# Adding the last two experts' rows by one-hot products on TensorE instead of through DRAM

**Trace summary.** How to read it: one execution, slowest core, us unless ns; L and a number is a source line. 1 busy time by engine, 2 the same in 40 slices (tenths; PEclk the granted TensorE clock), 3 DMA queues, 4 the chain that set the end, 5 groups by cost and what they waited for, 6 DMA issues and landing times.

```text
span 507.9 us, 7298 instructions
## 1 busy us (share of the span) xinstructions
PE 461.1 (91%) x2322; PEld 350.3 (69%) x2322; DVE 343.6 (68%) x727; ACT 279.4 (55%) x550; POOL 106.0 (21%) x153
## 2 busy tenths in 40 slices
PE   7799999999999999999999988999999999999200
PEld 7776677777767667868778857777777777777100
DVE  3848474757565746649615777986986985987086
ACT  4525454545454568747511533876875875875142
POOL 3020000000000001011000005055545655563311
PEclk9999999999999999999999979999999999999855
DMA  8159121212121210000004492999999899720354
GB/s 286 41 177 372 44 83 41 83 41 83 41 83 41 83 43 9 33 2 0 2 0 178 169 355 94 395 425 422 413 414 368 348 386 390 304 99 20 121 246 165
DMA packets 17475, 87.59 MB, mean 172 GB/s; under 512 B 5631, under 2 KB 5759, under 8 KB 12720
## 3 DMA queue, kind: packets, MB, share of 16 engines
q1 hardware_dynamic: 12416, 79.27, 40.3%
q0 software_dynamic: 5040, 8.08, 4.3%
HBM read 85.04 MB, written 12.58 MB: 192 GB/s over the span
## 4 chain that ended last, share of the span: by engine, by line
PE 76%; DVE 11%; issue 4%; DMA 4%; ACT 3%; SPq 0%; DVEq 0%; ACTq 0%; POOL 0%; POOLq 0%
PE bank L529 23%; PE bank L794 4%; PE bank L799 4%; PE bank L801 4%; PE bank L800 4%; PE bank L555 3%; PE bank L653 3%; PE bank L654 3%; PE bank L655 3%; PE bank L566 3%; PE bank L821 3%; PE bank L576 3%; PE bank L825 3%; PE bank L823 3%; DVE x_rows L1572 2%
## 5 line engine op out<-in xcount | busy, mean ns | idle before, releaser
L913 ACT ACTIVATE attn<-attn,neg_max 128x128 f32<-128x128 f32 (+3 forms) x48 | 26.6, 557 | 54.4 <-DVE neg_max L1217 54.4
L529 PE MATMUL bank<-hT_high,w_qv_high 128*128 128x512 f32 x128 | 52.3, 409 | 1.1 <-DVE hT_low L1184 0.6
L529 PE MATMUL bank<-hT_low,w_qv_high 128*128 128x512 f32 x128 | 50.1, 392 | 0.0
L529 PE MATMUL bank<-hT_high,w_qv_low 128*128 128x512 f32 x128 | 49.9, 390 | 0.0
L1507 DVE TENSOR_TENSOR set_low<-set,gu_high 128x1024 fp32r<-128x1024 f32 x36 | 43.0, 1220 | 3.1 <-issue 1.4
L454 POOL TENSOR_SCALAR_AFFINE_SELECT wide<-wide 128x128 f32<-128x128 f32 x8 | 4.0, 515 | 184.6 <-ACT wide L984 184.6
L1057 ACT ACTIVATE gu_high<-set 128x1024 fp32r<-128x1024 f32 x36 | 37.1, 1063 | 5.3 <-issue 3.1
L799 PE MATMUL bank<-gu_high,xT_high 128*128 128x512 f32 x96 | 39.0, 407 | 0.0
L800 PE MATMUL bank<-gu_high,xT_low 128*128 128x512 f32 x96 | 37.6, 391 | 0.0
L479 POOL COPY scatter_at<-slot_to 128x1 int32 x16 | 18.7, 1169 | 69.8 <-DVE wide L1531 69.8
L1217 DVE CUSTOM_DVE_ANT_0 attn<-bank,attn 128x128 f32<-128x128 f32 (+3 forms) x48 | 21.9, 487 | 16.2 <-issue 15.6
(11 more groups left out here) (251 smaller groups left out, 1195.8 us busy)
## 6 DMA issues: line engine op xcount, KB each, us to landing
set<-w_expert SPq DMA_DIRECT2D x12, 2048.0 KB, 18.6
w_raw<-w_qkv SPq DMA_DIRECT2D x24, 512.0 KB, 3.5
set<-w_expert SPq DMA_DIRECT2D x12, 1024.0 KB, 19.7
attn<-w_expert SPq DMA_DIRECT2D x4, 2048.0 KB, 19.1
mixer_w<-w_out SPq DMA_DIRECT2D x1, 4096.0 KB, 14.4
attn<-w_expert SPq DMA_DIRECT2D x4, 1024.0 KB, 13.5
set<-y_dram SPq DMA_DIRECT2D x4, 1024.0 KB, 7.8
x_rows<-x SPq DMA_DIRECT2D x4, 512.0 KB, 6.0
```

The costliest lines, as they stand in the source:

```text
L529: mm = pe.matmul(dst[:, :], w_split[w][of_w][:, c, :], hT[of_h][:, c, :], start=(c + k == 0), stop=(c == KC - 1 and k == 2))
L913: act.activation(prob[:, u % 4, 0:w], prob[:, u % 4, 0:w], ACT.Exp, bias=neg_max[:, u:u + 1], scale=-1.0, accum_out=den[:, u:u + 1]).then_ ...
```

**Starting point.**

| what | value |
|---|---|
| time, median of 3 runs (range) | 509.2 us (509.02 to 509.22) |
| the profiled execution | 510.16 us, span 507.9 us |
| busy share of the span: TensorE / VectorE / ScalarE / GpSimd | 91% / 68% / 55% / 21% |
| mean granted TensorE clock | 0.965 |
| fp32r product, 128x512, step from one to the next in the last expert (chain of waits) | 0.23 us |
| VectorE tensor-tensor, 128x1024 (L1507) | 1.22 us |
| VectorE scalar-tensor-tensor with a PSUM input, 128x512 (L1286) | 0.75 us |
| ScalarE copy from PSUM, 128x512 (L1086) | 0.59 us |
| ScalarE square with sum, 128x1024 (L1124) | 1.06 us |

**Computes.**

```python
def hierarchical_moe(h, ...):
    # g_w, g_idx: top-1 group; e_w, e_idx: top-2 experts inside it
    combine = g_onehot[..., None] * within[:, :, None, :]
    y = zeros
    for g in range(N_GROUPS):
        gate = einsum('bsd,edf->bsef', h, w_gate[g])
        up = einsum('bsd,edf->bsef', h, w_up[g])
        act = silu(gate) * up * combine[:, :, g, :, None]
        y = y + einsum('bsef,efd->bsd', act, w_down[g])
    return y

x = x + hierarchical_moe(rms_norm(x, ln2_g), ...)
return rms_norm(x, final_norm_g)
```

**Modification.** The slots of sets 2 and 3 of the last turn, the last two experts, no longer go through DRAM. ScalarE and VectorE scale their Y by the routing weight of each row and split it into a high and a low part (`round_y`, `split_y`); TensorE multiplies both with one-hot matrices that send slot rows to token rows, and accumulates in PSUM (`fold_rows`). All other rows are still scattered; they are loaded as soon as set 1 of the last turn has been scattered. Since no row of the last two experts is written, `y_dram` is filled with a copy of x early on, and the weight of each such row is set to zero (`kept`). Tiles 0 and 1 are combined on VectorE and get the folded rows added from PSUM; tiles 2 and 3 are summed wholly in PSUM, with x through the identity and the loaded rows through diagonal weights (`sum_rows`), as fp32 products. To prepare this, the routing weights of the last two slots are stored to DRAM and gathered by row ahead of the expert loop, and after the last SwiGLU VectorE makes the one-hot matrices, the weights kept and four diagonals, ahead of the split of the last down weights. In the loop each scatter is issued two steps later. The final scaling of all four tiles is on VectorE.

```diff
+SUM_TILES, FOLD = (2, 3), 2
...
+        ss, ss_half = sb("ss", [P, TILES]), sb("ss_half", [P, TILES])
...
+        weight_at, slot_weight = sb("weight_at", [P, FOLD], I32), sb("slot_weight", [P, FOLD])
+        fold_token, fold_from, kept = sb("fold_token", [P, FOLD]), slot_f, token_low
...
+        weight_diag = set0[:, 4 * D:4 * D + 2 * TOPK * P].rearrange("p (t k s) -> p t k s", t=2, k=TOPK)
...
+        fold_hot = set0_low[:, 5 * D:6 * D].rearrange("p (j t s) -> p j t s", j=FOLD, t=TILES)
+        y_high, y_low = (set2_low[:, i * FOLD * D:(i + 1) * FOLD * D].rearrange("p (j d) -> p j d", j=FOLD) for i in range(2))
...
+        def sum_bank(t, half):
+            return bank[((0, 1), (3, 4), (5, 6), (7, 2))[t][half]]
+        def y_bank(j, half):
+            return sum_bank(TILES - FOLD + j, half)
...
                 load_w(n, 2)
+            for k in range(TOPK):
+                sp.dma_start(y_dram[k * SEQ:(k + 1) * SEQ, :], x).then_inc(y_made, 16)
...
+            last = sp.value_load(turns_i[0:1, 1:2], min_val=EXPERT_TURNS - 1, max_val=EXPERT_TURNS * SLOT_TURNS - 1)
+            sp.wait_ge(slots_ready, 1)
+            sp.dma_start(weight_dram.rearrange("(t p k) o -> p k t o", p=P, k=TOPK), weight[:, :, :].unsqueeze(3),
+                         allow_slow_non_contiguous=True).then_inc(weight_stored, 16)
...
+            scatters = [sp.to_reg(turns * 16), sp.to_reg(last * 16)]
             for b in range(SETS):
-                sp.wait_ge(scattered[b], turns * 16)
+                sp.wait_ge(scattered[b], scatters[b >= SETS - FOLD])
...
-            with pool.Fori(0, turns) as it:
...
+            own.step(pool.memset(slot_weight[:, :], 0.0))
+            own.step(pool.tensor_copy(weight_at[:, :], slot_to[:, bass.ds(last * SETS + (SETS - FOLD), FOLD)]))
+            pool.wait_ge(weight_stored, 16)
+            for j in range(FOLD):
+                pool.indirect_dma_start(out=slot_weight[:, j:j + 1], out_offset=None, in_=weight_dram,
+                                        in_offset=bass.IndirectOffsetOnAxis(ap=weight_at[:, j:j + 1].bitcast(U32), axis=0),
+                                        bounds_check=last_row, oob_is_err=False).then_inc(weight_in, 16)
+            pool.wait_ge(y_made, 16 * TOPK)
+            for b in range(SETS):
+                pool.wait_ge(xT_done, b + 1)
+                gather(1, b)
+                if b >= FOLD:
+                    scatter(0, b - FOLD)
+            with pool.Fori(1, turns) as it:
+                own.enter(it - 1, 2 * SETS)
                 for b in range(SETS):
                     pool.wait_ge(xT_done, it * SETS + b + 1)
                     gather(it + 1, b)
-                    scatter(it, b)
-            pool.wait_ge(gain_in, 48)
-            for t in range(2):
-                pool.wait_ge(scaled, t + 1)
-                pool.tensor_tensor(h2_rows[:, t, :], h2_rows[:, t, :], gain_row[:, :], ALU.mult).then_inc(out_ready[t], 1)
+                    scatter(*((it, b - FOLD) if b >= FOLD else (it - 1, b + FOLD)))
...
+                into = [sum_bank(TILES - 1, half) for half in range(2)] if end else Y
...
-            spin(END_SPINS, bank[7], x_rows[:, 0, 0:512])
+            spin(END_SPINS, bank[7], x_rows[:, TILES - 1, 0:512])
             down(last, SETS - 1, end=True)
+            def sum_rows(t, parts):
+                if TOPK in parts:
+                    pe.wait_ge(kept_ready, 1)
+                    pe.wait_ge(y_in[t], 16)
+                for half in range(2):
+                    for part in parts:
+                        w, src = (ident[:, :], x_rows[:, t, :]) if part == 0 else \
+                            (weight_diag[:, t - TILES // 2, part - 1, :], y_pairs[t][:, (part - 1) * D:part * D])
+                        pe.matmul(sum_bank(t, half)[:, :], w, src[:, half * 512:(half + 1) * 512], start=(part == 0),
+                                  stop=False, skip_group_check=True)
+            def fold_rows(t, j, end=False):
+                for half in range(2):
+                    cols = slice(half * 512, (half + 1) * 512)
+                    pe.wait_ge(y_split, 2 * j + half + 1)
+                    for of in (y_high, y_low):
+                        mm = pe.matmul(sum_bank(t, half)[:, :], fold_hot[:, j, t, :], of[:, j, cols],
+                                       start=(t not in SUM_TILES and j == 0 and of is y_high), stop=(end and of is y_low), skip_group_check=True)
+                    if end:
+                        mm.then_inc(folded, 1)
+            for half in range(2):
+                pe.wait_ge(xT_ready[half], last * SETS + (SETS + 1))
+            pe.wait_ge(fold_ready, 1)
+            fold_rows(0, 0)
+            fold_rows(1, 0)
+            sum_rows(2, (0,))
+            fold_rows(2, 0)
+            fold_rows(0, 1, end=True)
+            fold_rows(1, 1, end=True)
+            sum_rows(2, (1, 2))
+            fold_rows(2, 1, end=True)
+            sum_rows(3, (0, 1, 2))
+            fold_rows(3, 0)
+            fold_rows(3, 1, end=True)
         @block.scalar
@@ -1112,35 +1183,39 @@
                 for b in range(SETS):
                     expert_step(it, b)
             split_down_high(last, SETS - 1, end=True)
-            evac_y0(last, SETS - 2)
+            def round_y(j):
+                if j == 0:
+                    act.wait_ge(weight_in, 16 * FOLD)
+                for half in range(2):
+                    act.wait_ge(y_done, last * (2 * SETS) + (2 * (SETS - FOLD + j) + half + 1))
+                    act.activation(y_high[:, j, half * 512:(half + 1) * 512], y_bank(j, half)[:, :], ACT.Copy,
+                                   scale=slot_weight[:, j:j + 1]).then_inc(y_rounded, 1)
             evac_actT(last, SETS - 1)
-            evac_y0(last, SETS - 1)
+            round_y(0)
+            round_y(1)
             act.preload_act_table_set("natural_log_exp_and_others")
             own = Tally(act, act_end)
             def square_x(t):
-                act.wait_ge(x2_ready, TOPK * (t + 1))
-                act.activation(h2_rows[:, t, :], x_rows[:, t, :], ACT.Square, accum_out=ss[:, t:t + 1]).then_inc(sq2_done, 1)
+                if t not in SUM_TILES:
+                    act.wait_ge(x2_ready, 2 * t + 2)
+                    act.activation(h2_rows[:, t, :], x_rows[:, t, :], ACT.Square, accum_out=ss[:, t:t + 1]).then_inc(sq2_done, 2)
+                    return
+                for half, total in enumerate((ss, ss_half)):
+                    act.wait_ge(folded, 2 * t + half + 1)
+                    act.activation(h2_rows[:, t, half * 512:(half + 1) * 512], sum_bank(t, half)[:, :], ACT.Square,
+                                   accum_out=total[:, t:t + 1]).then_inc(sq2_done, 1)
             def last_root(t):
                 root(var[:, t:t + 1], rs[:, t:t + 1], lambda: act.wait_ge(root_in, 12 + t), root_ready)
-            def scale_x(t):
-                act.wait_ge(refined, t + 1)
-                act.activation(h2_rows[:, t, :], x_rows[:, t, :], ACT.Copy, scale=rs[:, t:t + 1]).then_inc(scaled, 1)
-            square_x(0)
-            square_x(1)
-            last_root(0)
-            last_root(1)
-            scale_x(0)
-            square_x(2)
-            scale_x(1)
-            last_root(2)
-            square_x(3)
-            last_root(3)
+            for t in range(TILES):
+                square_x(t)
+                last_root(t)
         @block.vector
@@ -1557,56 +1632,78 @@
             with dve.Fori(1, turns) as it:
                 for b in range(SETS):
                     expert_step(it, b)
+            own.step(dve.tensor_copy(fold_token[:, :], slot_of[:, bass.ds(last * SETS + (SETS - FOLD), FOLD)]))
+            own.mark(dve.scalar_tensor_tensor(out=fold_from[:, :, :], in0=token_high[:, :, :], scalar=-1.0 / TOPK,
+                                              in1=fold_token[:, :].unsqueeze(2).to_broadcast([P, FOLD, TILES]),
+                                              op0=ALU.mult, op1=ALU.add))
+            own.step(dve.tensor_scalar(kept[:, :, :], tmp_f[:, :, :], iota[:, bass.ds(last * SETS + (SETS - FOLD), 1)], None, ALU.is_lt))
+            dve.wait_ge(y_done, last * (2 * SETS) + 2)
+            dve.tensor_tensor(fold_hot.rearrange("p j t s -> p (j t) s"),
+                              iota[:, 0:P].unsqueeze(1).to_broadcast([P, FOLD * TILES, P]),
+                              fold_from[:, :, :].rearrange("p j t -> p (j t)").unsqueeze(2).to_broadcast([P, FOLD * TILES, P]),
+                              ALU.is_equal).then_inc(fold_ready, 1)
+            own.step(dve.tensor_tensor(kept[:, :, :], kept[:, :, :], weight[:, :, :], ALU.mult))
+            for t in SUM_TILES:
+                for k in range(TOPK):
+                    diag = dve.tensor_scalar(weight_diag[:, t - TILES // 2, k, :], ident[:, :], kept[:, k, t:t + 1], None, ALU.mult)
+            diag.then_inc(kept_ready, 1)
             split_down_low(last, SETS - 1, end=True)
-            evac_y1(last, SETS - 2)
```

(93 more changed lines are left out.)

**Predicted.** Experts bound by TensorE, which also sets the tail's end: last down product near 475.7 us, plus 18.0 to 493.7, then closing steps to 500.9, 7.0 less than 507.9; so 502.2 us of 509.2, range 499.5 to 505.5.

**After the run.** Change in run time: +1.1%.

The changed kernel took 515.15 us (median of 4 runs, 513.46 to 515.45) beside 509.21 us (509.02 to 509.29) of the kernel before. The ratio is 1.011, with a 95% interval of 1.0088 to 1.0132: it is slower, by about 1%. The profiled execution took 515.45 us, with a span of 513.7 us.

What follows compares the result with a forecast made beforehand.

Steps and rivals of the forecast that it cites:

- the change adds only small transfers and a few GpSimd steps that have slack: In the TensorE-bound expert part: the added transfers and GpSimd steps were given no cost.
- The tail: After the experts: scatter (3.2 us) and load (4.7 us) leave the path; end at 500.9 us, 7.0 us less than 507.9.
- the last activation split: On VectorE in the tail: the split ends near 472.4 us instead of 470.2.
- From the first folding product to the last: TensorE in the tail: twelve fp32 products 10.4 us and 32 fp32r products 7.6 us, together 18.0 us, to 493.7.
- Behind that: After TensorE's products: second square and sum 0.9 us, root and refinement 1.7, two half scalings 1.5, store 3.1.
- TensorE would set the end: In the tail: TensorE's products run to 493.7 us; VectorE's combine, splits, adds and tiles 0 to 2 finish before.
- The forecast's rival: In the tail: half clock after the gap ahead of the late down product, 18 us become 36, about 520 us; slower 0.05.
- The preparation on VectorE: Before the last splits: one-hot matrices 1.2 us, weights and diagonals about 2 us; last down product ends 2.2 us later.

**Why the prediction was wrong.**

**The main cause: a wait on GpSimd for a store that took 20.6 us, with a row gather behind it.** The forecast held that in the expert part "the change adds only small transfers and a few GpSimd steps that have slack". This step failed: it put the cost in the expert part at nothing, and it was 14.1 us. The routing weights are stored to DRAM as 4 KB in 1024 pieces of 4 bytes, on the same queue as 6 MB of expert weights issued just before. GpSimd waits 25.75 us for this store, and the row gather of the fifth expert stands behind that wait in its program. TensorE then sat idle for 12.2 us; with the lower clock after it (0.50 granted, 1.2 GHz), the expert part became 14.1 us longer. With the row gathers of the fifth to eighth expert and the two scatters between them issued ahead of the wait, and all else as changed, the kernel took 500.8 us, against 515.15: 14.3 us less. With the store, the wait and the two small gathers alone added to the kernel before, it took 522.6 us, against 509.2: 13.4 us more. The two agree within the scatter. The 500.8 us are also what the tail's gain of 8.3 us alone would give, 509.2 - 8.3 = 500.9 us.

**Why the slack was misjudged.** The forecast counted the bytes and the steps, not what the engine that waits has still to issue. A wait of GpSimd does not cost GpSimd's idle time, which was worth nothing; it costs the lateness of everything behind it. The rows of the fifth expert were wanted at 341.8 us, and the store landed at 340.5, before the small gathers (3.4 us) and the row gather (9.4 us to landing) had begun.

**Two things made the store slow.** With the store issued ahead of the loads of the third and fourth expert it landed in 8.8 us instead of 20.6: the rest was its place in the queue. "DMA: Bandwidth & Descriptors" of the Trainium skill, section "Queues, rings and completion order", says that on each DMA engine the descriptors of a ring are consumed in ring order; the 20.6 against 8.8 us agree with that. The part that is its own shows where the kernel before got only the store, the wait and the two small gathers: from 332 to 340 us 88 GB/s were moved, where 430 GB/s flow before. How the small pieces bring that about is not shown. Nearly all of them had begun by 334 us, and the DMA share from 338 to 340 us was only 0.20. The same page, under "Specifications", names 512 bytes as the least size for full rate; these pieces have 4, and the 88 GB/s agree with it. With the store ahead of the loads its own time met the first row gathers, TensorE waited 5.9 us at the second expert, and the kernel took 508.0 us, not the 500.8 us of the one with the gathers ahead of the wait.

**The tail came as forecast, and a little better.** The forecast took 7.0 us off the tail; it was 8.3 us (33.7 us from the last SwiGLU to the end, 42.0 before). Term by term: the last activation split ends 5.8 us after the SwiGLU starts, forecast 6.5, mostly because the preparation took 2.8 us and not 3.2. From the first folding product to the last, TensorE worked 17.3 us (489.0 to 506.3), forecast 18.0. Behind that came 7.4 us, forecast 7.2. Scatter and load are off the path: no product of the tail waits for a loaded row. That TensorE would set the end is right: the chain of waits runs through its products (L906 and L897) until 506.3 us.

**The forecast's rival was the wrong one.** The way to a slower kernel was put into the tail, as half the clock after the gap ahead of the last down product. That gap was 1.7 us and the clock stayed at 1.00. A clock loss did happen, but in the expert part, where TensorE was idle for 12.2 us, and it was 2.2 us.

**The preparation on VectorE.** It was forecast to delay the last down product by 2.2 us. Counted from the SwiGLU to the split of the last activation the delay was 1.6 us (5.41 us, before 3.85). The preparation was also moved behind the splits, in the kernel with the gathers ahead of the wait: that split then began 2.1 us sooner after the SwiGLU, and the tail was 1.3 us shorter in the trace. In whole times (501.8 against 500.8 us) the difference drowns in a scatter of 4 to 6 us.

**What stays open.** With the gathers ahead of the wait, TensorE still waits 1.75 us for the fifth expert's weights. They are issued right behind the store on the same queue. In the four kernels where the store stands there they took 26.9 to 30.1 us to land; in the kernel before, without a store, 19.3 us, and with the store ahead of the other loads 18.7 us. So the late weights go with the store ahead of them. Why the store holds up what is behind it is open: a store without small pieces wasn't tried.

**What to carry to other kernels.**

When a change adds a wait to an engine that has slack, look at what stands behind the wait in that engine's program and when it is wanted, not at the engine's busy share: here an engine that is busy for 19% of the time stopped one that is busy for 93%. Price a small transfer by its pieces and by what is in its queue, not by its bytes, and place its wait as late as its first use allows: the weights gathered here were wanted some 140 us later. And read a slower result by stretches first; here a gain of 8.3 us in the tail hid under a loss of 14.1 us elsewhere.

**What the runs showed of the hardware.**

- While a store of 4 KB in 1024 pieces of 4 bytes was in flight, 88 GB/s were moved in all from 332 to 340 us, against 430 GB/s without it: (430 - 88) GB/s x 8 us = 2.7 MB of weights that were not moved. Ahead of the loads and beside three row gathers it landed in 8.8 us, behind 6 MB of them in 20.6 and 21.3 us, and in 25.6 and 25.9 us in the two kernels that issued row gathers and a scatter meanwhile.
- In the kernel before, the row gather of one expert landed in 4.4 and 5.2 us before the loads of the third and fourth expert began, and in 9.4 us among them; beside the 4-byte store it took 11.5 us.
- After 12.2 us of idle time TensorE came back at 0.50 of its clock, and the expert that began at that clock took 2.2 us more. Behind gaps of 1.7 and 1.75 us the clock was 1.00; behind one of 2.1 us it was 0.50 for at least 2 us.
